# Layer 0's head norm taken per token and chunk, and its output product split between the sample chunk's rounds and a plain fp32 rest

**Profile.** The page is one execution under the profiler, slowest core; times in us unless marked ns, Lnnn a source line. Parts: engine busy times, 40 slices in busy tenths (PEclk is TensorE's granted clock), DMA queues, the critical chain, the costliest instruction groups (busy, mean ns, idle before and its releaser), DMA issues.

```text
span 2182.1 us, 38327 instructions
## 1 busy us (share of the span) xinstructions
PE 1953.0 (90%) x14768; PEld 1806.5 (83%) x14768; DVE 1045.7 (48%) x1643; ACT 653.9 (30%) x992; POOL 887.4 (41%) x737
## 2 busy tenths in 40 slices
PE   5999968888677999999997999889887999999995
PEld 3999957787574999999996999655556999999994
DVE  3887446555326254254354533465553353352443
ACT  3553322322123333222223122244434332222220
POOL 3445433122123755455457323000014754464554
PEclk9999999999868999999998999999997999999997
DMA  4222200000403422222221331487761422222211
GB/s 118 58 68 74 70 7 1 0 0 0 106 1 97 110 87 77 87 87 78 86 67 43 100 121 61 172 313 276 275 220 44 114 78 87 81 83 77 84 51 47
DMA packets 241701, 196.78 MB, mean 90 GB/s; under 512 B 7363, under 2 KB 221509, under 8 KB 241355
## 3 DMA queue, kind: packets, MB, share of 16 engines
q1 hardware_dynamic: 233548, 166.20, 25.4%
q10 hardware_dynamic: 8064, 29.36, 3.6%
HBM read 183.01 MB, written 12.53 MB: 90 GB/s over the span
## 4 chain that ended last, share of the span: by engine, by line
PE 75%; DVE 12%; POOL 3%; issue 3%; ACT 3%; DMA 2%; ACTq 1%; SPq 1%; POOLq 0%; DVEq 0%
PE PS L613 71%; DVE f L1141 5%; PE PS L616 3%; DVE f L1138 2%; DVE f L1251 1%; POOL f L2037 1%; POOL f L2014 1%; ACT f L1647 1%; ACT f L1650 1%; ACTq L1938 1%; DMA f<-in_cache_k 1%; DMA f<-in_a_conv_w 1%; ACTq L1936 1%; DVE f L1533 0%; ACT r L1650 0%
## 5 line engine op out<-in xcount | busy, mean ns | idle before, releaser
L613 PE MATMUL PS<-r,r 128*128 128x288 f32 (+1 forms) x10080 | 1340.5, 295 | 23.3 <-DVE r L1141 14.5
L613 PEld LDWEIGHTS PS<-r,r 128*128 128x128 f32 x10080 | 1329.4, 190 | 29.1 <-issue 15.0
L1141 DVE TENSOR_TENSOR f<-PS,f 128x512 f32<-128x512 f32 (+7 forms) x455 | 226.7, 523 | 608.0 <-PE PS L613 559.4
L2165 POOL TENSOR_TENSOR r<-f,r 128x1024 fp32r<-128x1024 f32 x128 | 311.8, 2439 | 315.6 <-ACT r L1650 315.6
L1650 ACT ACTIVATE r<-f 128x1024 fp32r<-128x1024 f32 (+4 forms) x265 | 262.2, 997 | 585.4 <-PE PS L613 438.3
L613 PE MATMUL PS<-f,f 128*32 128x256 f32 (+14 forms) x1878 | 256.5, 396 | 64.5 <-POOLq L2039 19.4
L2014 POOL TENSOR_TENSOR f<-f,f 128x512 f32<-128x512 f32 (+2 forms) x155 | 158.1, 1038 | 306.0 <-DVE f L1141 165.2
L616 PE MATMUL PS<-f,f 128*128 128x128 f32 (+5 forms) x1234 | 181.8, 291 | 97.5 <-DVE f L1141 34.5
L613 PEld LDWEIGHTS PS<-f,f 128*32 128x32 f32 (+5 forms) x1878 | 152.9, 160 | 134.7 <-issue 82.6
L616 PEld LDWEIGHTS PS<-f,f 128*128 128x128 f32 (+5 forms) x1234 | 142.2, 150 | 137.4 <-issue 59.2
L1650 ACT ACTIVATE f<-PS 128x512 f32<-128x512 f32 (+5 forms) x225 | 122.7, 562 | 401.9 <-PE PS L616 217.0
(11 more groups left out here) (68 smaller groups left out, 671.7 us busy)
## 6 DMA issues: line engine op xcount, KB each, us to landing
f<-in_f_w_up SPq DMA_DIRECT2D x88, 512.0 KB, 3.9
f<-in_cache_k SPq DMA_DIRECT2D x64, 512.0 KB, 5.1
f<-in_cache_v ACTq DMA_DIRECT2D x56, 512.0 KB, 6.7
f<-in_a_w_in SPq DMA_DIRECT2D x32, 512.0 KB, 4.2
f<-in_f_w_down SPq DMA_DIRECT2D x32, 512.0 KB, 3.9
f<-in_w_kv SPq DMA_DIRECT2D x8, 1024.0 KB, 5.4
out<-f SPq DMA_DIRECT2D x13, 512.0 KB, 3.3
f<-in_f_w_down SPq DMA_DIRECT2D x16, 384.0 KB, 3.4
```

The source lines that it names most:

```text
L613: return nc.tensor.matmul(out, lhsT, rhs, start=start, stop=stop)
L1141: return V.tensor_tensor(out, a, b, op)
L2165: G_.tensor_tensor(upW.lo2[n], upW.raw2[n], upW.hi_f[n], ALU.subtract).then_inc(w_lo, 1)
```

**Timings so far.**

- median of three runs: 2183.51 us
- profiled execution: 2183.94 us, its span 2182.1 us
- PE busy: 1953.0 us (90%)
- PE weight loads: 1806.5 us (83%)
- DVE, ACT, POOL busy: 1045.7, 653.9 and 887.4 us
- mean granted clock of PE: 0.952

**Computes.**

```python
def gdn_mixer(h, ...):
    ...                                   # q, k, v, z, beta, g from h @ w_in
    o, S = gated_delta_chunked(q, k, v, g, beta, delta0)
    o = rmsnorm(o, o_gain) * jax.nn.silu(z)     # per token and head, over A_DV = 128
    y = o.reshape(B, L, A_VD) @ w_out           # 1024 x 1024
    return y, S, conv_new
# afterwards  h = h + y;  h = h + conv_ffn(rmsnorm(h, f_norm))
```

**Patch.** Round 17 goes. In the prompt chunks DVE writes round 16's output to `qkvT`, over the chunk's own q, with tokens on the partitions. While the next chunk runs, ACT sums its squares per token and head with an accumulating activation, takes Ln and Exp over eight numbers per token, and scales the output by them; PE transposes it behind round 12; DVE multiplies it into `zT`; ACT and DVE split that into `zh` and `zl`. Chunk 0 stands outside the loop. The sample chunk has a last such step of its own, in which Ln's table is fetched ahead.

The output product is cut by tokens. For the first three chunks (384 tokens) it stays in three parts, in 16 pieces of half a block (12 matmuls of 384 columns); in the sample chunk one piece stands behind each of rounds 1 to 13 and three with rounds 14 and 15. The last chunk and the samples (192 tokens) are multiplied behind the delta stage in plain fp32, from unsplit weights in six slots. Blocks 0 and 1 are loaded and split ahead, during the prompt chunks; SP loads blocks 2 to 7 behind the sample states, and all eight a second time for the plain part. The decay of the sample states moves into DVE's round 14, a quarter at a time; their update is cut into eight halves with two banks each.

```diff
-        R_DVE = [1, 3, 4, 5, 6, 7, 8, 9, 10, 11, 12, 14, 16, 17]
+        R_DVE = [1, 3, 4, 5, 6, 7, 8, 9, 10, 11, 12, 14, 16]
-        ROUNDS = 17
+        ROUNDS = 16
...
# SP
+            sp.wait_ge(out_rows, 16 * 2)
+            for m in range(2):
+                out_weights(m, woutS[m])
             sp.wait_ge(gdv[1], NT * len(R_DVE))
...
-            first_two(w_out, woutA.raw, ld_wo)
+            for m in range(2, KB):
+                sp.wait_ge(w_lo, W_WO[0] + m - 1)
+                out_weights(m, woutS[m % 2])
+            for m in range(6):
+                if m < 2:
+                    sp.wait_ge(w_lo, W_WO[0] + KB - 1 + m)
+                else:
+                    sp.wait_ge(cm_done, M_WO[0] - 1 + (m - 2) // 2)
+                out_weights(m, woutS[m])
...
# PE
+            def turn_out(c, g, src, bank):
+                pe.wait_ge(f_sc, 2 * c + g + 1)
+                for u in range(4):
+                    last = tr(PS[:, bank, u * P:(u + 1) * P], src[:, u, :])
+                last.then_inc(f_tr, 1)
+            def out_piece(n):
+                m, k0 = n // 2, 4 * (n % 2)
+                if k0 == 0:
+                    pe.wait_ge(w_lo, W_WO[0] + m + 1)
+                    pe.wait_ge(cm_evac, M_WO[0] - KB + m + 1)
+                for k in range(k0, k0 + 4):
+                    last = mm3(PS[:, 6 + m % 2, 0:SPLIT], woutA.hi[m % 2][:, k, :], woutA.lo[m % 2][:, k, :],
+                               zh[:, k, 0:SPLIT], zl[:, k, 0:SPLIT], k == 0, k == KB - 1)
+                if k0:
+                    last.then_inc(cm_done, 1)
...
                     elif r == 14 and not sample:
+                        if done is not None:
+                            pe.wait_ge(f_z, 2 * done + g + 1)
...
-                        last.then_inc(s_prod, 1)
+                            last.then_inc(s_prod, 1)
+                        out_piece(13)
                         pe.wait_ge(s_prod_out, 1)
...
+                        if r == 12 and done is not None:
+                            for gg in range(2):
+                                if sample:
+                                    turn_out(done, gg, raw_out(done, gg), 4 + gg)
+                                else:
+                                    turn_out(done, gg, u4((gB if gg else gA)[:, KS, :]), 4 * gg + 3)
+                        if sample and r <= 13:
+                            if r == 1:
+                                pe.wait_ge(xl_ready, X_Z + 6)
+                            out_piece(r - 1)
+                        elif sample and r < 16:
+                            out_piece(r)
...
+            state(0)
+            state(1)
+            pe.wait_ge(gdv[0], (NT + 1) * len(R_DVE))
+            turn_out(NT, 0, u4(gA[:, OO, :]), 3)
+            for n in range(2, 6):
+                state(n)
+            pe.wait_ge(f_z, 2 * NT + 1)
...
+            for m in range(KB):
...
+                for k in range(KB):
+                    last = mm(PS[:, m % 4, 0:T - SPLIT], woutS[m % 6][:, k, :], zT[:, k, SPLIT:T], k == 0, k == KB - 1)
+                last.then_inc(cm_done, 1)
+                if m == 0:
+                    state(6)
+                    state(7)
...
# DVE
+            def out_gated(c, g):
+                dve.wait_ge(f_tr, 2 * c + g + 1)
+                z = zT[:, 4 * g:4 * g + 4, tokens(c)]
+                V.scalar_tensor_tensor(z, u4(PS[:, 4 + g if isinstance(c, int) else 4 * g + 3, :]),
+                                       hgT[:, 0:1], z, ALU.mult, ALU.mult).then_inc(f_z, 1)
+            def out_low(c, g):
+                dve.wait_ge(xh_ready, 2 * c + (X_Z + g + 1))
...
+            def out_early(m):
+                dve.wait_ge(cm_done, M_WO[0] - KB + m + 1)
+                tt(hT[:, m, 0:SPLIT], PS[:, 6 + m % 2, 0:SPLIT], hT[:, m, 0:SPLIT], ALU.add).then_inc(cm_evac, 1)
...
+                    if r == 12:
+                        for gg in range(2):
+                            out_gated(done, gg)
+                    if r == 14 and not sample:
+                        for gg in range(2):
+                            out_low(done, gg)
+                    if sample and 3 <= r <= 13 and r % 2:
+                        out_early((r - 3) // 2)
...
+                    if sample and r == 14:
+                        for u in range(4):
+                            dve.wait_ge(s_prod, u + 1)
+                            tt(SS[:, u], SS[:, u], bc(egS[:, u, :], P), ALU.mult).then_inc(s_decay, 1)
...
# ACT
+            def out_sums(c, raws):
+                for g, _ in raws:
+                    act.wait_ge(gdv[g], len(R_DVE) * c + len(R_DVE))
+                copy(tock, eps)
+                for g, src in raws:
+                    for u in range(4):
+                        last = f(junk[g][:, u * P:(u + 1) * P], src[:, u, :], ACT.Square, accum_out=ssq[:, 4 * g + u:4 * g + u + 1])
+                    if g == raws[-1][0]:
+                        link(last)
+                link(f(ssq, ssq, ACT.Ln, bias=eps, scale=1.0 / P))
+                link(f(ssq, ssq, ACT.Exp, scale=-0.5))
+            def out_scaled(g, src, dst):
+                for u in range(4):
+                    last = f(dst[:, u, :], src[:, u, :], ACT.Copy, scale=ssq[:, 4 * g + u:4 * g + u + 1])
+                last.then_inc(f_sc, 1)
+            def early_weights(m):
+                if m >= 2:
+                    act.wait_ge(cm_done, M_WO[0] - KB + m - 1)
+                act.wait_ge(ld_wo[m % 2], 16 * (m // 2 + 1))
+                weights(woutA, m % 2)
...
+                        if r == 2:
+                            out_sums(done, [(gg, raw_out(done, gg)) for gg in range(2)])
+                        if r == 7:
...                             # out_scaled for both groups
+                        if r == 13 and not sample:
+                            act.wait_ge(f_z, 2 * done + 2)
...                             # zh for both groups
+                        if sample and 3 <= r <= 11 and r % 2:
+                            early_weights(2 + (r - 3) // 2)
+                    if r == 9 and not sample and done is None:
+                        early_weights(0)
+                        early_weights(1)
...
# POOL
+            link(G_.memset(acc, 0.0))
+            for m in range(2, KB):
+                low(woutA, m % 2, W_WO[0] + m)
+                square_sum(m - 2, M_WO[0] - KB + m + 1, slice(0, SPLIT))
             pool.wait_ge(gac[0], (NT + 1) * len(R_ACT))
             for u in range(4):
                 v = gA[:, VN, u * P:(u + 1) * P]
                 mul(vexp[:, u], bu(v, 16), bc(seq16, P)).then_inc(s_vexp, 1)
```

More of the change, by code:

```diff
@@ L1370, in delta @@
                     ins.then_inc(out, 1)
-                    if r == 17:
-                        dve.wait_ge(gdv[g], len(R_DVE) * it + len(R_DVE))
-                        dve.sem_inc(o_out[g], 1)
+                for r, g in turns(groups):
+                    turn(r, g)
+                    if g == groups[-1] and done is not None:
+                        behind(r)
             dve.wait_ge(z_act, 8)
-            with dve.Fori(0, NT) as i:
-                ch.enter(DELTA_LINKS * i)
-                btile = beta[:, bass.ds(i, 1), :].rearrange("p a h -> p (a h)")
-                delta((0, 1), i, False)
-                ch.leave(DELTA_LINKS, NT)
@@ L1394, in _ @@
[L1394 to L1402 removed]
+            delta((0, 1), 0, False)
+            with dve.Fori(1, NT) as i:
+                ch.enter(DELTA_LINKS * i + (-DELTA_LINKS))
+                delta((0, 1), i, False, i + (-1))
+                ch.leave(DELTA_LINKS, NT - 1)
@@ L1404, in gain_in @@
+            for a in range(2):
+                za = z[:, :, a, :]
+                src = PS[:, 3, :].rearrange("p (u a n) -> p u a n", u=4, a=2)[:, :, a, :]
+                ins = V.scalar_tensor_tensor(za, src, hgT[:, 0:1], za, ALU.mult, ALU.mult)
+            ins.then_inc(f_z, 1)
+            for n in range(2, 6):
+                state(n)
             def gain_in(n):
@@ L1426, in residual @@
                     low(KB - 1, xbase, n)
-            residual(M_WO[0], X_F[0], 1)
+            for m in range(KB + 3):
+                if m < KB:
+                    dve.wait_ge(cm_done, M_WO[0] + m + 1)
+                    tt(hT[:, m, SPLIT:T], PS[:, m % 4, 0:T - SPLIT], hT[:, m, SPLIT:T], ALU.add).then_inc(cm_evac, 1)
+                if m == 0:
+                    state(6)
+                    state(7)
+                if m >= 3:
+                    low(m - 3, X_F[0], 1)
             def gated(l, p, w, m):
@@ L1790, in delta @@
                     if sample and r == 13:
-                        act.wait_ge(s_prod, 1)
+                        early_weights(7)
+                        f(tock, one, ACT.Ln)
+                        act.wait_ge(s_prod, 4)
                         act.wait_ge(s_out, 16)
                         copy(S.rearrange("p (b c) n -> p b (c n)", b=2), PS[:, 4:6, :]).then_inc(s_prod_out, 1)
-            with act.Fori(0, NT) as i:
```

(16 more changed lines are left out.)

241 lines of the change are left out of this document (125 added, 116 removed).

**Predicted.** PE was taken as close to the bound in the chunks but idle or at half clock for most of 140 us around the sample chunk. 4 + 12.7 + 0 - 64.6 = -47.9 gave about 2135.5 us, range 2112 to 2160.

**After the run.** New time over old: 0.9727, so faster.

The changed kernel takes 2124.59 us (median of four runs, 2122.46 to 2127.74) against 2183.66 for the kernel before (2182.46 to 2185.17): a ratio of 0.9727, 95% interval 0.9709 to 0.9744. The forecast of 2135.5 was 10.9 us too high. The span of the profiled execution fell from 2182.1 to 2123.6 us, 58.5 less, and the mean granted clock rose from 0.952 to 0.960.

A forecast was written before the change was run, and what follows sets the result against it.

The forecast's parts named there:

- A: Prompt chunk loop: round 17 goes, sums, transposes and splitting are added; +4 us, bounds -6 to +14.
- B: Sample chunk's rounds 1 to 13 with thirteen pieces of the output product: +12.7 us, bounds +5 to +54.
- C: Sample rounds 14 to 16, clock falling again in the state products, decays beside them: 0, bounds -10 to +10.
- D: From the sample's round 16 to the output product's end, 39.8 us instead of 104.4: -64.6 us, bounds -68 to -29.
- E: Behind the product, convolution-row wait, transposes and norm stay at 8.1 us: 0, bounds -2 to +4.
- The boundary: Between prompt chunks, without round 17, the next round 1 comes earlier: 2.1 us gained each time.
- The turning: Chunks 1 to 3: eight transposes behind round 12 plus DVE's gating, which PE's round 14 awaits: 1.8 us.
- ACT's sums: Behind round 2 of chunks 1 to 3: about 6.6 us on ACT, of which 1.6 us stay on the path.
- one hole: PE idle before the sample's round 5, ACT waiting for weight block 2 behind the state loads: 3.8 us.
- (a): Rival: PE stays at half clock in the sample stage; about +39, 2223 us; chance 0.09 with anything up to it.
- (b): Rival: weight loading and splitting pace the sample's rounds; about +18, 2154 us; chance 0.25 with other delays up to 2175.
- (c): Rival: everything hidden, no wait for block 2, clock holds in the state products; -72, 2112 us; chance 0.16.

The follow-up runs named there:

- the three edits: Changed kernel with weight blocks 2 and 3 asked for earlier, convolution rows after block 5, Exp table fetched before chunk 0: 2119.56 us, ratio 0.9704.
- The wide products: Changed kernel with the sample's 128 state products taking 128 columns of another operand instead of 16, output not the reference's: 2109.22 us (one run).
- without the hole: Changed kernel with weight blocks 2 and 3 asked for during the prompt chunks, ahead of the sample states: 2116.59 us, ratio 0.9697.

**Why the prediction was right, and where its sizes were off.**

The direction, the place and the order of the terms were right: PE idle and slow around the sample chunk paid for the work. Step by step, in the profiled executions:

| step | forecast | measured |
|---|---|---|
| up to the chunks | 0 | -2.0 |
| A, chunk loop | +4 | +4.7 |
| B, rounds 1 to 13 | +12.7 | +10.8 |
| C, rounds 14 to 16 | 0 | -1.8 |
| D, to the product's end | -64.6 | -67.9 |
| E, behind it | 0 | +0.2 |
| all that follows | 0 | -2.5 |
| sum | -47.9 | -58.5 |

The first and the last line, 4.5 us, belong to no step, so by that much the time is lower than the steps account for. The chunks' start lay between 288.7 and 295.2 us in the profiles taken of the changed kernel and its variants, and what follows varied too; no cause was looked for.

**A** came out at its size (its terms add to 4.4) with another make-up, which is luck. The boundary gained about what was forecast, 1.9 us for 2.1: from the end of DVE's round 16 to round 1 it was 3.2 us and is 1.3. The turning costs 1.7 where 1.8 was forecast (1.04 us of transposes and 0.66 of waiting). But ACT's sums, 5.7 us long instead of 6.6, left next to nothing of the 1.6 us per chunk on the path: chunks 1 to 3 grew by 0.27 us each on the mean, not 1.3, and chunk 2, where the clock was half for equally long before and after, not at all (65.5 us before, 65.4 now). The rest is in chunk 0, 62.6 us before and 66.5 now, where 0.5 had been allowed. It goes with the clock. Behind the chunk's first rounds the profile of before has no stretch at half clock. This one has two (302.2 to 305.6 and 315.9 to 319.3), and nine of the twelve other profiles, in which chunk 0 took 63.7 or 63.8 us, have one. What I had not seen is that tables were loaded in the chunks before, too: one load of 1.28 us stood at the start of each (291.9, 357.6, 424.0 and 489.5). Now chunk 0 has its load ahead of its first Exp, at 298.1, and each later chunk has the two of the sums and none at its start, so one more and not two. No time can be put on chunk 0's load: with it fetched ahead, in the three edits, the chunk took 63.8 us all the same.

**B**: there was one hole, where the forecast put it, but of 6.9 us instead of 3.8. The weights came 0.8 us later than worked out, and PE was through with piece 3 2.3 us earlier. Some 0.8 of that is the start-up of four rounds, which a round behind a piece mostly doesn't have; over all thirteen, 2.6 us were entered for it. The rest fits the half clock at the start, which the forecast had within its 4 us and this execution did not have (1.00 from 513.8 to 582.1). Slow rounds cost 2.5 us, all behind the hole. The clock of these rounds, 0.94, is above the 0.85 named; it was 0.83 before, since the 0.71 of the earlier trace rows takes in rounds 14 to 16.

**C**: the state products took 22.69 us, with 22.6 forecast. That the two meet is luck: the earlier trace rows has 25.11, the prediction doesn't show how 22.6 comes from it, and the profiles of the variants have 22.1 to 25.1. The wide products show what the fall of the clock took from that place: 9.7 us with the slow piece. Most of the 1.8 us less is in piece 13 and the eight transposes behind it, 4.4 us instead of 5.9, because the clock came back to 1.00 among them, at 646.96. The decays hid wholly, as forecast, and took 2.3 us each beside PE, not 4.8.

**D**: this is the step that was mis-sized by most, 36.5 us instead of 39.8. PE waited 1.1 us in it instead of 2.6, and its own work was 35.4 us instead of 37.2. POOL's expansion was entered at 4.6 us, from the earlier trace rows, and set the pace of three pairs. That row merges four instructions, and 4.6 is the length of none. Taken apart, in the trace of the kernel before, they are two of 3.6 us and two that ran beside DVE's decays, of 5.65 each:
```profile
641.12 7.17 POOL L2014 TENSOR_TENSOR f<-f,f 128x2048 f32<-128x2048 f32 x2 [66.33 <-ACT f L1650]
...
648.25 5.65 POOL L2014 TENSOR_TENSOR f<-f,f 128x2048 f32<-128x2048 f32 x1
```
The change parts the two engines' steps, and every expansion takes 3.58, so that behind the first pair PE waits only 0.29 us, for ACT. The run with the decays put back gives both slow figures again. In PE's own work the plain blocks took 2.60 us and not 2.74, 1.1 us over eight: I had scaled their time by columns from 128, and 99 instructions of 192 columns take 16.25 us, 0.164 each.

Of the rivals, (a), half clock throughout, would have needed what the pieces among the state products showed on a small scale: 40 us at 0.54. With a piece behind each round it did not happen. (b), the weights as the pace, was right for one block only, the one behind the state loads. (c), 2112, shows its parts in two runs: without the hole 2116.6, with the clock held in the products 2109.2 (one run, in which 9.7 of the 15 us are theirs).

**What to carry to other kernels.**

A duration read from a row holds for what ran beside it: when a change parts two engines' steps, or brings them together, look up the overlap before the number goes into a sum. A row that merges several instructions may give a mean that none of them has, so take them apart. Work for PE that was put one piece at a time into the waits of a chain of short rounds was paid to about a quarter here; a second piece in the same wait was paid in full. When a stage gets dense, look next for a load that is asked for behind others, since its wait grows as the rest shrinks.

**What the runs showed of the hardware.**

- 128 matmul instructions of 16 columns (two runs of 8) take 22.69 us, and the granted clock falls from 1.00 to 0.50 among them; the same number of 128 columns takes 14.45 us at 1.00. Whole pieces of 384-column matmuls between quarters did not raise it again: it stayed at 0.50 from 620.16 to 661.12.
- A DVE step of 128x2048 with both operands in SBUF takes 2.29 us with POOL idle and 5.69 in turn with POOL's expansions, which take 3.58 beside DVE's steps on PSUM and 5.65 so.
- An accumulating activation of 128 columns costs 0.29 us with its read, where 0.34 was taken from the earlier trace rows. The two loads for Ln and Exp came as in the earlier trace rows, 1.28 us each and nothing on top.
- At 192 columns an fp32r instruction takes 0.11 us, above what its columns would give by the sample's pieces (0.182 us at 384).
